# Two-layer attention and expert trunk: narrow projection and x first, ranks moved, item 17 summed, fewer clock products

### What does this kernel compute?

```python
cond = jax.nn.silu(c)
for l in range(DEPTH):
    mod = (cond @ w_ada[l] + b_ada[l])[:, None, :]
    sh1, sc1, gt1, sh2, sc2, gt2 = jnp.split(mod, 6, axis=-1)
    h = modulate(rms_norm(x, g_mix[l]), sh1, sc1)
    x = x + gt1 * hybrid_mixer(h, w_in[l], ...)    # z = h @ w_in: qa, ka, va, qb, kb, vb, gates; two attentions; w_out
    h = modulate(rms_norm(x, g_ffn[l]), sh2, sc2)
    x = x + gt2 * grouped_moe(h, w_router, w_gate[l], w_up[l], w_down[l])   # 32 experts, top 2 in one group
```

### What does the change do?

The order of the input blocks becomes kb, qa, ka, qb, va. The first load is x and then the constants, before any conditioning item. TensorE does the first norm before conditioning item 0, and six clock products follow each of items 0, 1 and 2. In layer 1 item 17 is no longer a direct product ahead of the projection; it is reduced on the other engines and carried into item 18. The token-major transposes are grouped as four chunks for each token half, and then two and two chunks for both halves. The rank product comes before the gather and not behind it. The counts of clock products in routing are smaller by one per layer, and the one ahead of the gather is gone.

```diff
-WARM = (12, 8, (58, 62), 4)
+WARM = (12, 8, (52, 56), 24)
...
-Z_KINDS = ["qa", "ka", "kb", "qb", "va"]
+Z_KINDS = ["kb", "qa", "ka", "qb", "va"]
...
-DIRECT = (0, 1, 2, 3, 16, 17)
-AFTER_Z = {0: {"qb": [4]}, 1: {"qb": [18]}}
-IN_HEADS = {0: dict(zip(range(3, NH, 2), range(5, 12))), 1: dict(zip(range(3, NH, 2), range(19, 24)))}
+DIRECT = (0, 1, 2, 3, 16)
+AFTER_Z = {0: {"qb": [4]}, 1: {"qb": [17]}}
+IN_HEADS = {0: dict(zip(range(3, NH, 2), range(5, 12))), 1: dict(zip(range(3, NH, 2), range(18, 24)))}
...
-CARRIED = (5, 6, 7, 9, 10, 11, 13, 14, 15, 19, 21, 22, 23)
+CARRIED = (5, 6, 7, 9, 10, 11, 13, 14, 15, 18, 19, 21, 22, 23)
...
-            stream(0)
             vector(IN_X)
             vector(IN_CON)
-            for n in range(1, 4):
+            for n in range(4):
                 stream(n)
...
             def token_squares(l, q):
                 g = ("H2", l, q)
                 full_wait(act, g)
-                act.activation(hT[:, 2 * q:2 * q + 2, :].rearrange("p c t -> p (c t)"), ps(g)[:, :], ACT.Square,
-                               scale=D ** -0.5, accum_out=sq_mean[:, q // 2, q % 2:q % 2 + 1]).then_inc(s_ssq, 1)
+                for t in (q,) if q < 2 else range(TT):
+                    n = 4 * P if q < 2 else 2 * P
+                    at = 0 if q < 2 else t * n
+                    act.activation(hT_flat[:, 512 * q + at:512 * q + at + n], ps(g)[:, at:at + n], ACT.Square,
+                                   scale=D ** -0.5, accum_out=sq_mean[:, max(q - 1, 0), t:t + 1]).then_inc(s_ssq, 1)
...
             def token_rstd(l):
-                dve.wait_ge(s_ssq, 4 * (l + 1))
-                link(dve.scalar_tensor_tensor(nw[:, 0, 0:TT], sq_mean[:, 0, :], EPS, sq_mean[:, 1, :], ALU.add, ALU.add))
+                dve.wait_ge(s_ssq, 6 * l + 4)
+                link(dve.scalar_tensor_tensor(sq_sum[:, 3, :], sq_mean[:, 0, :], EPS, sq_mean[:, 1, :], ALU.add, ALU.add))
+                dve.wait_ge(s_ssq, 6 * l + 6)
+                link(dve.tensor_tensor(nw[:, 0, 0:TT], sq_sum[:, 3, :], sq_mean[:, 2, :], ALU.add))
                 inv_sqrt(TT)
...
             def norm(l):
...
-                ada(16 if l else 1)
-                keep_clock(l, WARM[l == 0])
+                if l:
+                    ada(16)
+                keep_clock(l, WARM[0])
                 g = ("RB", l)
...
                 if l:
-                    ada(17)
+                    keep_clock(l, WARM[1])
...
             def project_out(l):
...
+                            if half == 1 and q == 3 and u == 0:
+                                token_major(l, 2)
                         if half == 1:
                             full_inc(ins, g)
                         if half == 1 and q >= 2:
-                            for n in (0, 1) if q == 2 else (2, 3):
+                            for n in (0, 1) if q == 2 else (3,):
                                 token_major(l, n)
...
             def route(l):
...
-                keep_clock(l, WARM[3])
-                pe.wait_ge(s_h2, 4 * l + 4)
+                g = ("RANK", l)
+                begin(g)
+                pe.matmul(ps(g)[:, 0:2 * NE], upper, sel, start=True, stop=False, skip_group_check=True)
+                ins = pe.matmul(ps(g)[:, NE:2 * NE], ones, sel[:, 0:NE], start=False, stop=True, skip_group_check=True)
+                full_inc(ins, g)
+                pe.wait_ge(s_h2, 6 * l + 6)
                 for half in range(2):
                     g = ("XS", l, half)
...
-                g = ("RANK", l)
-                begin(g)
-                pe.matmul(ps(g)[:, 0:2 * NE], upper, sel, start=True, stop=False, skip_group_check=True)
-                ins = pe.matmul(ps(g)[:, NE:2 * NE], ones, sel[:, 0:NE], start=False, stop=True, skip_group_check=True)
-                full_inc(ins, g)
...
-            ada(0)
             norm(0)
-            for n in range(2, 4):
+            for n in range(4):
                 ada(n)
-
-            keep_clock(0, 8)
+                keep_clock(0, WARM[3] if n < 3 else 8)
```

More of the change, by code:

```diff
@@ L95 @@
 ADA = [(l, jp, cp) for l in range(DEPTH) for jp in range(3) for cp in range(4)]
-Z_KINDS = ["qa", "ka", "kb", "qb", "va"]
+Z_KINDS = ["kb", "qa", "ka", "qb", "va"]
 ZN = [(k, t) for k in Z_KINDS for t in range(TT)]
-QN = [(k, t) for k in ("qa", "ka", "kb", "qb") for t in range(TT)]
+QN = [(k, t) for k in Z_KINDS[:4] for t in range(TT)]
 ADA_BATCHES = len(ADA) // 4
@@ L135, in weight_items @@
     for l in range(DEPTH):
-        items += [("ada", 16), ("ada", 17)] if l else []
+        items += [("ada", 16)] if l else []
         for n, k in enumerate(Z_KINDS):
@@ L243, in psum_groups @@
         g += [("LOGIT", l), ("POS", l)]
-        g += [("XS", l, c) for c in range(2)] + [("RANK", l)]
+        g += [("RANK", l)] + [("XS", l, c) for c in range(2)]
         g += [("MOE", l)]
@@ L318, in build @@
         rden = sb("rden", [P, 2, TT])
+        sq_sum = sb("sq_sum", [P, 4, TT])
         WORK = 11776
@@ L372, in build @@
         wr_bias = hs[:, 1, 0:NE]
-        sq_mean = den
+        sq_mean = sq_sum[:, 0:3, :]
         part_sum = hx_flat[:, 0:T]
@@ L519, in released @@
             if k == "H2":
-                return [(s_h2, 4 * l + r[1] + 1)]
+                return [(s_h2, 6 * l + (1, 2, 4, 6)[r[1]])]
             if k == "POS":
@@ L781, in token_squares @@
                 full_wait(act, g)
-                act.activation(hT[:, 2 * q:2 * q + 2, :].rearrange("p c t -> p (c t)"), ps(g)[:, :], ACT.Square,
-                               scale=D ** -0.5, accum_out=sq_mean[:, q // 2, q % 2:q % 2 + 1]).then_inc(s_ssq, 1)
+                for t in (q,) if q < 2 else range(TT):
[3 more added lines that the diff above has]
+                                   scale=D ** -0.5, accum_out=sq_mean[:, max(q - 1, 0), t:t + 1]).then_inc(s_ssq, 1)
             def h2_out(l, q):
                 g = ("H2", l, q)
-                act.activation(h2[:, q % 2, 4 * (q // 2):4 * (q // 2) + 4, :],
-                               ps(g)[:, :].rearrange("p (c n) -> p c n", c=4), ACT.Copy,
-                               scale=rstd[:, q % 2:q % 2 + 1]).then_inc(s_h2, 1)
+                for t in (q,) if q < 2 else range(TT):
+                    n = 4 if q < 2 else 2
+                    at = 0 if q < 2 else t * n * P
+                    first = 0 if q < 2 else 2 * q
+                    act.activation(h2[:, t, first:first + n, :], ps(g)[:, at:at + n * P].rearrange("p (c n) -> p c n", c=n),
+                                   ACT.Copy, scale=rstd[:, t:t + 1]).then_inc(s_h2, 1)
             def xs_out(l, src, part, half, s_ready):
@@ L1489, in scores @@
                 if h < HA:
-                    pe.wait_ge(s_qT, 8 * l + 4)
+                    pe.wait_ge(s_qT, 8 * l + 6)
                     q, k = qT["qa"][:, h // 2], kT["ka"][:, h // 2]
@@ L1599, in token_major @@
                 for n in range(4):
-                    t, cc = q % 2, 4 * (q // 2) + n
+                    t, cc = (q, n) if q < 2 else (n // 2, 2 * q + n % 2)
                     pe.wait_ge(s_x1, 8 * l + cc + 1)
@@ L1731, in expert @@
                             pe.wait_ge(s_xb, n - l)
+                            if e == 1:
+                                pe.wait_ge(s_rank, l + 1)
                             xb = xblk[:, j]
@@ L1753, in expert @@
                         pe.wait_ge(s_yc, n - 1)
-                        if e == 2:
-                            pe.wait_ge(s_rank, l + 1)
                         combine(j, s_last if e == NE + 1 else s_cb, e == 2, e == NE + 1)
```

### What does the profiler show before the change?

How to read it: one execution, slowest core, us unless ns; L and a number is a source line. 1 busy time by engine, 2 the same in 40 slices (tenths; PEclk the granted TensorE clock), 3 DMA queues, 4 the chain that set the end, 5 groups by cost and what they waited for, 6 DMA issues and landing times.

```text
span 1408.0 us, 21387 instructions
## 1 busy us (share of the span) xinstructions
PE 1375.0 (98%) x8896; PEld 858.1 (61%) x8896; DVE 431.3 (31%) x1190; ACT 212.9 (15%) x498; POOL 39.6 (3%) x70
## 2 busy tenths in 40 slices
PE   6999999999999999999999999999999999999997
PEld 4557789755555555555445677986555555555553
DVE  2577744511111111111147672242111111111112
ACT  2224310211000000000022333021110000000001
POOL 0000000000000000000000000000000000000000
PEclk9999999999999999999999999999999999999999
DMA  9946788699999999999997466538999999999995
GB/s 370 388 177 239 313 341 362 253 410 402 421 426 428 429 427 430 427 430 428 427 394 265 184 268 266 239 120 331 404 413 428 428 427 429 429 428 429 427 430 218
DMA packets 62591, 509.83 MB, mean 362 GB/s; under 512 B 7872, under 2 KB 10688, under 8 KB 31808
## 3 DMA queue, kind: packets, MB, share of 16 engines
q1 hardware_dynamic: 60224, 507.85, 87.6%
q10 hardware_dynamic: 2304, 1.10, 0.3%
HBM read 507.85 MB, written 1.05 MB: 361 GB/s over the span
## 4 chain that ended last, share of the span: by engine, by line
PE 85%; DMA 7%; DVE 4%; issue 2%; ACT 1%; SPq 0%; DVEq 0%; ACTq 0%
PE bank L1668 31%; PE bank L1689 15%; PE bank L1471 8%; PE bank L1701 8%; PE bank L1544 5%; PE bank L1579 4%; PE bank L1560 4%; DMA ring<-in_w_up_dram 3%; DMA extra<-in_w_up_dram 3%; DMA ring<-in_w_in_dram 2%; PE bank L1657 2%; PE bank L1677 1%; PE bank L1527 1%; PE bank L1509 1%; PE bank L1679 1%
## 5 line engine op out<-in xcount | busy, mean ns | idle before, releaser
L1668 PE MATMUL bank<-ring,hT 128*64 128x256 f32 x3296 | 389.6, 390 | 1.1 <-DMA ring<-in_w_up_dram 1.0
L1668 PEld LDWEIGHTS bank<-ring,hT 128*64 128x64 f32 x3296 | 235.7, 134 | 133.7 <-issue 9.8
L1301 DVE SCALAR_TENSOR_TENSOR work<-work,bank 128x256 f32<-128x256 f32 x64 | 26.9, 421 | 482.2 <-ACT work L907 482.2
L1689 PE MATMUL bank<-ring,work 128*64 128x512 f32 x688 | 157.1, 598 | 0.7 <-ACT work L911 0.7
L1701 PE MATMUL bank<-work,hT 64*128 64x256 f32 x1024 | 127.9, 389 | 2.0 <-DVE hT L1309 2.0
L1471 PE MATMUL bank<-ring,hT 128*128 128x512 f32 (+1 forms) x320 | 126.8, 555 | 0.8 <-DMA ring<-in_w_in_dram 0.8
L1309 DVE COPY hT<-bank 128x512 f32<-128x512 f32 x64 | 44.2, 691 | 258.0 <-PE bank L1689 258.0
L1701 PEld LDWEIGHTS bank<-work,hT 64*128 64x128 f32 x1024 | 93.6, 186 | 37.1 <-issue 24.3
L1544 PE MATMUL bank<-hT,ring 128*128 128x256 f32 x512 | 116.0, 380 | 0.0
L1544 PEld LDWEIGHTS bank<-hT,ring 128*128 128x128 f32 x512 | 94.8, 190 | 12.2 <-issue 0.7
L1689 PEld LDWEIGHTS bank<-ring,work 128*64 128x64 f32 x688 | 45.6, 136 | 88.5 <-issue 87.6
(11 more groups left out here) (188 smaller groups left out, 955.6 us busy)
## 6 DMA issues: line engine op xcount, KB each, us to landing
ring<-in_w_gate_dram SPq DMA_DIRECT2D x63, 2048.0 KB, 19.1
ring<-in_w_down_dram SPq DMA_DIRECT2D x43, 2048.0 KB, 21.0
ring<-in_w_up_dram SPq DMA_DIRECT2D x42, 2048.0 KB, 20.4
ring<-in_w_ada_dram SPq DMA_DIRECT2D x24, 2048.0 KB, 12.8
extra<-in_w_up_dram SPq DMA_DIRECT2D x22, 2048.0 KB, 20.4
extra<-in_w_down_dram SPq DMA_DIRECT2D x21, 2048.0 KB, 19.9
ring<-in_w_in_dram SPq DMA_DIRECT2D x16, 2048.0 KB, 17.6
ring<-in_w_out_dram SPq DMA_DIRECT2D x4, 2048.0 KB, 15.8
```

What stands on the lines that cost most here:

```text
L1301: dve.scalar_tensor_tensor(th[:, j], th[:, j], 1.0, bank[GU + j][:, 0:256], ALU.add, ALU.mult).then_inc(s_swish, 1)
L1668: ins = pe.matmul(dst[64 * half:64 * half + 64, g * 256:g * 256 + 256], xb[:, cc, :], wv[:, cc, :, half, :], start=(cc == 0 and g == 0), s ...
L1689: ins = pe.matmul(bank[DOWN][64 * out_half:64 * out_half + 64, :], hx[:, j, v * P + 64 * half:v * P + 64 * half + 64], wv[:, m, :, out_hal ...
```

### How long did it take before?

| | before |
|---|---|
| time, median of 3 | 1410.14 us (1407.77 to 1412.21) |
| profiled execution, its own time | 1409.89 us |
| its span | 1408.0 us |
| TensorE busy | 1375.0 us (98%) |
| TensorE weight loads (overlap) | 858.1 us (61%) |
| VectorE busy | 431.3 us (31%) |
| ScalarE busy | 212.9 us (15%) |
| GpSimd busy | 39.6 us (3%) |
| DMA | 509.83 MB, mean 362 GB/s |

### What was predicted before the run?

TensorE, busy 98% of the span, was taken to bound the kernel. Start 1.5, layer 1 start 0.2 and routing 1.4 us summed to 3.1 us saved, so 1407.0 us; range 1403.8 to 1409.8 us.

### What happened to the run time?

New time over old: 1.0061, so slower.

| | before | after |
|---|---|---|
| time, median of 6 | 1410.63 us (1407.77 to 1412.21) | 1418.96 us (1416.52 to 1422.04) |
| ratio to before | | 1.0061, 95% interval 1.0045 to 1.0078 |
| span of the profiled execution | 1408.0 us | 1415.7 us |
| TensorE busy | 1375.0 us | 1381.4 us |

A forecast was written before the change was run, and what follows sets the result against it.

The forecast's parts named there:

- half a chance of saving 0.8 us: Start: 18 extra clock products between conditioning items, given half a chance of preventing the clock drop that cost 1.6 us; counted 0.8 us.
- the last item lands last: Start: the last conditioning item still lands last, the bytes ahead being the same, so x first brings nothing by itself.
- The bad case: Narrow block paces TensorE on ScalarE, clock drops once more, expert loops wait for weights: 1413 us; slower overall given 0.05.
- The narrow block and x first: Start: half-size kb block lands earlier, removing the 0.7 us wait for w_in; x first brings nothing by itself.
- Item 17: Layer 1 start: its 1.92 us direct product leaves TensorE, but ScalarE's modulation paces the chunks; 0.2 us gained.
- Routing: Both layers: one fewer clock product gives 0.2 us, ranks 0.6 us, transpose grouping 0.1 us; net 0.7 us a layer.
- The turned chunks in groups of four, two and two: Routing: four transposes go inside the last projection quad, shortening the tail by as much; 0.1 us gained.
- moving the ranks: Routing: the ranks took 0.75 us between gather and first expert product; in the idle before the gather, about 0.6 us saved.

### Why was the prediction wrong?

**The main cause.** The 18 clock products between the four conditioning items made the kernel slower, in two ways. With them alone taken out of the changed kernel it took 1411.22 us, against 1418.96 with them and 1410.63 before; with the new start alone (x first, the norm first, and these products) the kernel before took 1420.25 us.

- **First way: they stand in the chain that the first projection waits for.** The prediction gave them half a chance of saving 0.8 us and no cost, on the ground that TensorE waits for weights there and that the last item lands last whatever stands ahead. That is the step that failed: the end of TensorE's work on the items, and not the landing of the last, then set the start. It was never asked whether the products fit into the waits. Six of them take 2.8 us, and a 2 MB item on TensorE 1.86 us. With the norm moved ahead of all items TensorE can begin the first only at 19.1 us, and four items and three stretches of clock products make 4 x 1.86 + 3 x 2.79 = 15.8 us, an end at 34.9 us. The weights of the last item were there by 28.3 us: in three variants without these products between the items it began at 28.24, 28.29 and 28.34 us, each time after waiting for them. With the products it began at 33.0 us. The rows of before would have given the price, since three such products had taken 1.56 us. Scale and shift came 5.9 us later, and so did the projection, at 39.82 us and not 33.94. Part was given back in the projection, which shortened the delay to 4.5 us at the heads. Over all profiles the heads of layer 0 began 4.5 to 5.4 us later than before with these products between the items, and 0.2 to 1.8 us later without them.
- **Second way: they move the instructions behind them.** In layer 1, TensorE stood 2.38 us in the middle of a norm, with nothing on record to wait for. This was in none of the terms. With 18 tiny products in the first 3 us, where TensorE has nothing to do, instead of the 18 between the items, the pause came again after the same 14 records and lasted 2.32 us. With the 18 kept and 46 tiny ones put ahead of them, 64 in all with four records each, it was gone, and the time fell to 1414.18 us; the rest of these 4.8 us fits the clock, which in that profile fell neither at the first projection nor in the gather of layer 1. So the pause hangs on where the instructions of layer 1 lie, and not on the timing. The packet of instructions itself comes 1.6 to 1.9 us after the first product of that norm in all seven kernels. In the three with a pause TensorE goes on 2.4 to 2.7 us after it; in the other four it has products up to that time. That the products behind the pause are those of the block being fetched is the reading that fits; no record names the instructions in a packet.
- **The clock was not held.** The half chance of 0.8 us was lost as well in the profile: the granted clock was 0.50 in 38 to 40 us, around the small products of the condition rows, as it had been 0.60 in 34 to 38 us before. It stayed at 1.00 there in two other kernels with the same 18 products, so half a chance was a fair guess; the price was the error.

The bad case that the prediction named, 1413 us by pacing on ScalarE and by weights that the expert loops wait for, is not what came. ScalarE held the first projection of layer 1 for 0.44 us, and the experts' products waited 3.2 us for w_up in all, against 2.9 us before.

**The narrow block and x first** were to bring 0.7 us from the missing wait for w_in. That wait is gone in the kernel without the 18 products, but the projection started at 34.51 us, 0.57 us later than before, and the heads at 101.27 us against 101.07. The wait moved to the last conditioning item, whose weights came at 28.2 us where before it could begin near 27.2; why they came later, with the same bytes ahead, is open. Nothing was gained.

**Item 17** was mis-sized in the safe direction. Two clock products of 1.03 us had taken its place. From the norm of layer 1 to the heads it was 75.05 us before (714.00 to 789.05) and 74.44 us without the pause (719.52 to 793.96), 0.6 us less where 0.2 was forecast. The reason for the small gain was right: with one of the two products gone, TensorE waits 0.44 us for ScalarE at the first chunk.

**Routing** was forecast 0.7 us shorter in each layer. From the first turned chunks to the first expert product it was 23.08 us before and 23.22 us in the run with 46 tiny products ahead, where the windows show the full clock throughout, in layer 0, and 22.46 and 22.63 us in layer 1: 0.15 us longer each time. The turned chunks in groups of four, two and two cost 0.40 us, not 0.1 (from the first group to the start of the second norm's root on VectorE 7.61 us before, 8.01 after). That delay goes through VectorE's chain, so that TensorE then waited 0.43 us for the selection in layer 1, where its clock products had been the later ones. In layer 0 moving the ranks uncovered the next wait, 0.74 us for VectorE's copy of the condition rows. A gain on an engine that is about to wait for another isn't a gain.

**What stays open.** The gather of layer 1 took 5.26 to 5.44 us at a low clock in the changed kernel and in three of its variants, and 3.81 us in the kernel before and in two others. The clock fell with the routing's clock products at their old numbers and stayed up with the smaller numbers, so these don't decide it; each kernel has but one profile. It is worth 1.5 us of the measured difference at most. In the changed kernel without the 18 products the gather of layer 0 was slow too (5.44 us), and yet that kernel is as fast as the one before.

### What carries over to other kernels?

Before a filler is put between pieces of a chain, add up pieces and fillers from the point where the first can start, and compare the start of the last piece with the arrival of its input: here 33.0 us against 28.3. When one stage shows a pause that nothing released, look for an instruction packet shortly before it, in the undisturbed kernel as well, and for what changed in the number of instructions ahead; a change of the same count in an idle stretch tests it without touching the work. Gains in a chain that passes between engines are worth what the next wait leaves of them.

### What did the runs show of the hardware?

TensorE stood 2.32 to 3.10 us in the middle of the norm behind the experts and the overflow branch (`pe.If(count > overflow_at)`), in three kernels, and not at all in the four others, though one instruction packet fell near the start of that norm in each of the seven. Moving the code by 64 products of four records each (two loads, two products) removed the pause. The Trainium skill, Runtime: NRT & Kernel Launch, section Instruction fetch mechanics, says that instructions come in blocks of 256, that crossing into the next block is mostly hidden, and that a taken branch whose target lies outside the window forces a fetch before execution goes on. The same section of the Trainium skill gives a block 16 KiB, and the traces agree: the queue of these packets moved 0.72 MB in 44 packets, about 16 KB each. The 256 fits too: 64 x 4 = 256 records brought back the placing without a pause, with 45 packets where the changed kernel, with the 18 between its items or without them, has 44. No other number was tried, so another shift might have removed the pause as well. Where TensorE stood, the fetch was not hidden, at 2.3 us or more; that the branch forced it is not shown.

The behaviour of the clock was as uneven: the changed kernel and the same kernel with 46 tiny products more at its start have the same gather code, after 1.60 and 1.61 us of idle time, and it took 5.26 us in the one and 3.81 us in the other. The Trainium skill, TensorE: Matmul & The Clock Gate, Part 1, says that what is paid at the low clock varies from run to run of one kernel; the profiles here fit that, but each is of another kernel and can't prove it.
